# A mixture-of-experts layer on one core: the down bias added once per token at the end, the final combine inside the expert stage, and empty lanes left out of the gather

**Profile.** How to read it: one execution, slowest core, us unless ns; L and a number is a source line. 1 busy time by engine, 2 the same in 40 slices (tenths; PEclk the granted TensorE clock), 3 DMA queues, 4 the chain that set the end, 5 groups by cost and what they waited for, 6 DMA issues and landing times. The chain is left out here.

```text
span 1910.4 us, 28484 instructions
## 1 busy us (share of the span) xinstructions
PE 1731.0 (91%) x10507; PEld 1301.9 (68%) x10507; DVE 1462.1 (77%) x1348; ACT 1040.9 (54%) x943; POOL 308.2 (16%) x220
## 2 busy tenths in 40 slices
PE   5999999857978739999999999999999999999991
PEld 2446666426953437888888888888888888888871
DVE  3643444467654538999999999999999999999983
ACT  3112222333312417777777777777777777777760
POOL 0000000005001010322222222222222222222110
PEclk7999999668988859999999999999999999999996
DMA  9584111210023188999999999999999999999944
GB/s 355 239 293 147 39 51 73 91 29 15 13 104 105 67 305 318 367 382 378 387 381 377 387 380 374 387 383 378 380 389 376 385 384 372 390 382 375 389 158 157
DMA packets 114345, 522.48 MB, mean 273 GB/s; under 512 B 14236, under 2 KB 16582, under 8 KB 79176
## 3 DMA queue, kind: packets, MB, share of 16 engines
q1 hardware_dynamic: 101580, 483.53, 64.4%
q0 software_dynamic: 9360, 34.08, 7.1%
q10 hardware_dynamic: 3340, 3.95, 0.6%
HBM read 490.92 MB, written 30.57 MB: 273 GB/s over the span
## 5 line engine op out<-in xcount | busy, mean ns | idle before, releaser
L2097 DVE TENSOR_TENSOR ex_weights_lo<-weight_ring,ex_weights_hi 128x2048 fp32r<-128x2048 f32 x256 | 574.0, 2284 | 4.1 <-ACT ex_weights_hi L2035 0.8
L2035 ACT CAST ex_weights_hi<-weight_ring 128x2048 fp32r<-128x2048 f32 x256 | 487.2, 1914 | 119.3 <-PE banks L2206 91.3
L2185 PE MATMUL banks<-ex_weights_hi,ex_rows_hi_lo 128*128 128x512 f32 x2048 | 517.1, 395 | 3.3 <-ACT ex_weights_hi L2035 3.3
L2185 PEld LDWEIGHTS banks<-ex_weights_hi,ex_rows_hi_lo 128*128 128x128 f32 x2048 | 382.0, 189 | 87.8 <-issue 6.8
L2102 DVE TENSOR_TENSOR ex_weights_lo<-weight_ring,ex_weights_hi 128x2048 fp32r<-128x2048 f32 x128 | 293.2, 2294 | 52.6 <-ACT ex_weights_hi L2042 52.5
L2042 ACT CAST ex_weights_hi<-weight_ring 128x2048 fp32r<-128x2048 f32 x128 | 244.7, 1914 | 101.1 <-PE banks L2185 101.1
L2185 PE MATMUL banks<-ex_weights_lo,ex_rows_hi_lo 128*128 128x512 f32 x1024 | 274.8, 390 | 0.0
L2206 PE MATMUL banks<-ex_weights_hi,ex_rows_hi_lo 128*128 128x512 f32 x1024 | 259.2, 396 | 2.1 <-ACT ex_weights_hi L2042 2.1
L2206 PEld LDWEIGHTS banks<-ex_weights_hi,ex_rows_hi_lo 128*128 128x128 f32 x1024 | 191.3, 189 | 54.4 <-issue 13.2
L2185 PEld LDWEIGHTS banks<-ex_weights_lo,ex_rows_hi_lo 128*128 128x128 f32 x1024 | 192.5, 188 | 41.2
L2206 PE MATMUL banks<-ex_weights_lo,ex_rows_hi_lo 128*128 128x512 f32 x512 | 137.7, 391 | 0.0
(11 more groups left out here) (371 smaller groups left out, 1838.9 us busy)
## 6 DMA issues: line engine op xcount, KB each, us to landing
weight_ring<-in_moe_w_gu SPq DMA_DIRECT2D x256, 1024.0 KB, 10.9
weight_ring<-in_moe_w_down SPq DMA_DIRECT2D x128, 1024.0 KB, 10.8
weight_ring<-in_w_ada SPq DMA_DIRECT2D x8, 2048.0 KB, 7.6
weight_ring<-in_w_in SPq DMA_DIRECT2D x6, 2048.0 KB, 16.9
weight_ring<-in_w_ada SPq DMA_DIRECT2D x8, 1024.0 KB, 20.5
weight_ring<-in_cache_k SPq DMA_DIRECT2D x24, 256.0 KB, 3.1
weight_ring<-in_cache_v SPq DMA_DIRECT2D x24, 256.0 KB, 4.0
arena<-in_x_prompt SPq DMA_DIRECT2D x8, 512.0 KB, 17.8
```

Source lines behind the costliest of these rows:

```text
L2035: nc.scalar.copy(hi_of(i), raw_chunk(m, i)).then_inc(q["gu_hi"], 1)
L2097: V.tensor_sub(lo_of(i), raw_chunk(m, i), plain(hi_of(i))).then_inc(q["gu_lo"], 1)
L2185: last = T.matmul(m.bank[n], x[:, i, :], w[:, n * 512:(n + 1) * 512], start=False, stop=(i == GU - 1 and w is lo))
```

**Starting point.**

| what | value |
|---|---|
| median of 3 runs | 1918.68 us (1912.62 to 1919.42) |
| profiled execution | 1912.36 us, its span 1910.4 us |
| PE busy | 1731.0 us, 91% of the span |
| DVE busy | 1462.1 us, 77% |
| ACT busy | 1040.9 us, 54% |
| POOL busy | 308.2 us, 16% |
| moved by DMA | 522.48 MB, mean 273 GB/s |

**Reference program.**

```python
def moe_ffn(h, router_w, router_b, w_gu, b_gu, w_down, b_down):
    logits = xt @ router_w + router_b
    top_val, top_idx = lax.top_k(logits, TOP_K)
    top_w = jax.nn.softmax(top_val, axis=-1)
    ...
    def expert_block(args):
        e, toks = args
        gu = x_pad[toks] @ w_gu[e] + b_gu[e]
        gate = jnp.minimum(gu[:, :D_EXPERT], SWIGLU_LIMIT)
        up = jnp.clip(gu[:, D_EXPERT:], -SWIGLU_LIMIT, SWIGLU_LIMIT)
        act = (up + 1.0) * gate * jax.nn.sigmoid(gate * SWIGLU_ALPHA)
        return act @ w_down[e] + b_down[e]
    outs = lax.map(expert_block, (blk_e, slot_tok.reshape(n_blocks, blk)))
    y = jnp.zeros((n_tok + 1, D), jnp.float32).at[slot_tok].add(outs.reshape(-1, D) * slot_w[:, None])
    return y[:n_tok].reshape(B, T, D)
...
h2 = rms_norm(x, norm2_g) * (1.0 + sc2) + sh2
x = x + gt2 * moe_ffn(h2, router_w, router_b, moe_w_gu, moe_b_gu, moe_w_down, moe_b_down)
```

**Patch.** The down bias leaves the blocks: the two small matmuls that open the down banks go, and with them the load of the bias row and SyncE's wait for it; the first product of the down chunk opens the bank. In its place the routing stage makes a 32x520 table of each token's weight for each expert, and after the last block TensorE multiplies it, in ten float32 matmuls, with the 32x1024 down biases; VectorE multiplies that with the gate row and adds x2. The down bias no longer needs its three bf16 parts, so the routing stage splits 2048 columns of bias, not 3072.

The combine stage is gone. Its loads of x2 and of the gate row stand in SyncE's queue right after the last gate-and-up chunk is free, in the weight ring's space; the sums are loaded once GpSimd has seen its last add land, and multiply, add and store follow in the expert stage.

The gather gives an index above the bound to lanes without a token, and the bound leaves their rows out; `xg` is cleared once at the start. The first add to the sums, one of zeros ahead of the first gather, is gone, and in the first block the first four chunks are split before the gathered rows.

```diff
--- before.py
+++ after.py
@@ -1527,9 +1527,9 @@
...
             act.wait_ge(q["idx_mm"], 1)
             nc.scalar.copy(m.slot_weight[:, :], m.bank[0][:, BLOCKS:2 * BLOCKS]).then_inc(q["idx_done"], 1)
+            act.wait_ge(q["by_expert_psum"], 1)
+            nc.scalar.copy(m.token_weights, m.psum[0:EXPERTS, 512:512 + TOK])
...
+            link(V.tensor_mul(prod, hot, along(m.weights[:, :], EXPERTS)))
+            V.tensor_reduce(by_expert, prod.rearrange("p (t c) e -> p t e c", c=TOPK), AXX, ALU.add).then_inc(q["by_expert"], 1)
             dve.wait_ge(q["idx_mm"], 1)
             dve.wait_ge(q["idx_done"], 1)
             found = m.bank[0][:, 0:BLOCKS]
-            link(V.tensor_scalar(ocmp_f, found, -1.0, 0.0, ALU.add, ALU.max))
+            link(V.tensor_scalar(ocmp_f, found, 0.0, float(2 * ROWS), ALU.is_equal, ALU.mult))
+            link(V.scalar_tensor_tensor(ocmp_f, found, -1.0, ocmp_f, ALU.add, ALU.add))
...
+            pe.wait_ge(q["by_expert"], 1)
+            for t in range(NT + 1):
+                r = rows_of(t)
+                last = T.transpose(m.psum[0:EXPERTS, 512 + t * P:512 + t * P + r], by_expert[0:r, t, :], m.ident[0:r, 0:r])
+            last.then_inc(q["by_expert_psum"], 1)
...
-        a = sb("plain", 5 * D + D // 2)
+        a = sb("plain", 5 * D)
...
-        down_bias = a.take(D // 2, rows=GUP).bitcast(BF16)
+        w = Arena(m.wring)
+        x2 = w.take(NT + 1, D)
+        row_p = w.take(D)
+        row_s = w.take(D, rows=NB)
+        b_down = w.take(D, rows=EXPERTS)
+        total = w.take(NT + 1, D)
+        assert w.at <= GU * CH
...
-            def load_dn(b, e, bias_only=False):
-                sp.wait_ge(q["down_bias_free"], b + 1)
-                sp.dma_start(down_bias, bias_rows(e)[:, 2 * D:3 * D]).then_inc(q["down_bias_in"], 16)
-                if bias_only:
-                    return
+            def load_dn(b, e):
                 for i in range(DN):
                     sp.wait_ge(q["dn_lo"], DN * b + i + 1)
...
+            def last(b):
+                sp.wait_ge(q["gu_lo"], GU * (b + 2))
+
+            all_blocks(sp, first, body, last)
+            sp.dma_start(b_down, io["moe_b_down"][0]).then_inc(q["b_down_in"], 16)
+            sp.dma_start(row_p, m.mod_dram[NB:NB + 1, 5 * D:6 * D].broadcast_to([P, D])).then_inc(q["row_in"], 16)
+            sp.dma_start(row_s, m.mod_dram[0:NB, 5 * D:6 * D]).then_inc(q["row_in"], 16)
+            for t in range(NT + 1):
+                r = rows_of(t)
+                sp.dma_start(x2[0:r, t, :], m.x2_dram[t * P:t * P + r, :]).then_inc(x2_in[t], 16)
+            sp.wait_ge(q["sums_done"], 1)
+            for t in range(NT + 1):
+                r = rows_of(t)
+                sp.dma_start(total[0:r, t, :], m.sum_dram[t * P:t * P + r, :]).then_inc(total_in[t], 16)
+            for t in range(NT + 1):
+                r = rows_of(t)
+                sp.wait_ge(q["summed"], t + 1)
+                dst = io["y_prompt"][0, t * P:(t + 1) * P, :] if t < NT else io["y_sample"][:, 0, :]
+                sp.dma_start(dst, total[0:r, t, :]).then_inc(q["out"], 16)
+            sp.wait_ge(q["out"], 16 * (NT + 1))
 
...
-            nc.gpsimd.memset(y, 0.0).then_inc(q["ones_set"], 1)
+            nc.gpsimd.memset(xg, 0.0).then_inc(q["ones_set"], 1)
...
-                                             in_offset=bass.IndirectOffsetOnAxis(ap=idx, axis=0)).then_inc(q["xg_in"], 16)
+                                             in_offset=bass.IndirectOffsetOnAxis(ap=idx, axis=0), bounds_check=TOK - 1,
+                                             oob_is_err=False).then_inc(q["xg_in"], 16)
...
-            def add_rows(b):
-
-                pool.wait_ge(q["y_out"], 16 * (b + 1))
+            def add_rows(b, first=None):
+
+                if b is not first:
+                    pool.wait_ge(q["y_out"], 16 * b)
+                pool.sem_inc(q["y_free"], 1)
                 pool.wait_ge(q["y_copied"], b + 2)
-                add(nc.gpsimd.tensor_copy(sum_idx, m.sum_idx[:, bass.ds(b, 1)]), b + 2)
+                add(nc.gpsimd.tensor_copy(sum_idx, m.sum_idx[:, bass.ds(b, 1)]), b + 1)
 
             def stretch(b0, b1):
 
                 for b in range(3):
                     gather(b0 + b)
-                with pool.Fori(b0, b1 - 3) as b:
+                if b0 == 0:
+                    gather(3)
+                    add_rows(0, first=0)
+                with pool.Fori(max(b0, 1), b1 - 3) as b:
                     gather(b + 3)
                     add_rows(b)
                 for b in range(b1 - 3, b1):
                     add_rows(b)
-                pool.wait_ge(q["y_out"], 16 * (b1 + 1))
-
-            add(nc.gpsimd.tensor_copy(sum_idx, m.sum_idx[:, 0:1]), 1)
+                pool.wait_ge(q["y_out"], 16 * b1)
+
             stretch(0, EXPERTS)
             more = pool.value_load(m.more_expert[0:1, MORE:MORE + 1], min_val=0, max_val=MORE)
             with pool.If(more > 0):
                 stretch(EXPERTS, BLOCKS)
+            pool.sem_inc(q["sums_done"], 1)
 
...
-                act.wait_ge(q["y_out"], 16 * (b + 1))
+                act.wait_ge(q["y_free"], b + 1)
...
             def first(b, further):
+                gu_split(b, 0, 1, 2, 3)
                 xt_split(b)
-                gu_split(b, 0, 1, 2, 3)
...
+            dve.wait_ge(q["row_in"], 32)
+            gate_row = lambda t: (row_p if t < NT else row_s)[0:rows_of(t), :]
+            for t in range(NT + 1):
+                r = rows_of(t)
+                part = (gate, up)[t % 2][0:r, :]
+                dve.wait_ge(q["token_bias_mm"], t + 1)
+                if t >= 2:
+                    dve.wait_ge(q["x2_biased"], t - 1)
+                at = (0, 2, 6, 4, 0)[t] * 512
+                V.tensor_mul(part, m.psum[0:r, at:at + D], gate_row(t)).then_inc(q["biased"], 1)
+                dve.wait_ge(x2_in[t], 16)
+                dve.wait_ge(q["biased"], t + 1)
+                V.tensor_add(x2[0:r, t, :], x2[0:r, t, :], part).then_inc(q["x2_biased"], 1)
+            for t in range(NT + 1):
+                r = rows_of(t)
+                dve.wait_ge(total_in[t], 16)
+                V.tensor_mul(total[0:r, t, :], total[0:r, t, :], gate_row(t)).then_inc(q["gated"], 1)
+                dve.wait_ge(q["gated"], t + 1)
+                dve.wait_ge(q["x2_biased"], t + 1)
+                V.tensor_add(total[0:r, t, :], total[0:r, t, :], x2[0:r, t, :]).then_inc(q["summed"], 1)
 
...
-                pe.wait_ge(q["down_bias_in"], 16 * (b + 1))
                 pe.wait_ge(q["y_copied"], b + 1)
-                for n in range(2):
-                    last = T.matmul(m.bank[4 + n], ones3[0:GUP, :], down_bias[:, n * 512:(n + 1) * 512], start=True, stop=False)
-                last.then_inc(q["down_bias_free"], 1)
                 pe.wait_ge(q["actt_lo_done"], b + 1)
                 for i in range(DN):
...
-                                                start=False, stop=(i == DN - 1 and k == 1 and w is lo))
+                                                start=(i == 0 and k == 0 and x is act_lo), stop=(i == DN - 1 and k == 1 and w is lo))
...
+                pe.wait_ge(q["y_copied"], b + 2)
...
-def combine(nc, io, m):
...
+            pe.wait_ge(q["b_down_in"], 16)
...
+                if t == NT:
+                    pe.wait_ge(q["biased"], 1)
+                for n in range(2):
+                    done = T.matmul(bias_bank(t, n)[0:rows_of(t), :], m.token_weights[:, cols_of(t)],
+                                    b_down[:, n * 512:(n + 1) * 512], start=True, stop=True)
+                done.then_inc(q["token_bias_mm"], 1)
...
+        m.token_weights = small[0:EXPERTS, 600:600 + TOK]
...
-                  ("experts", experts), ("combine", combine)]
+                  ("experts", experts)]
```

More of the change, by code:

```diff
@@ L1529, in mix_and_route @@
         w = Arena(m.wring)
-        b_raw = w.take(3 * D, rows=EXPERTS)
-        b_rest = w.take(3 * D, rows=EXPERTS)
-        b_part = [w.take(3 * D // 2, rows=EXPERTS).bitcast(BF16) for _ in range(GUP)]
+        b_raw = w.take(2 * D, rows=EXPERTS)
+        b_rest = w.take(2 * D, rows=EXPERTS)
+        b_part = [w.take(D, rows=EXPERTS).bitcast(BF16) for _ in range(GUP)]
         a = Arena(m.arena)
@@ L1550, in mix_and_route @@
         prod = a.take((NT + 1) * TOPK, EXPERTS)
+        by_expert = a.take(NT + 1, EXPERTS)
         over = a.take(6, EXPERTS)
@@ L1569, in mix_and_route @@
                  "h2t_psum h2t_copied logit_mm logit_read top_done exp_done chosen_done rank_mm rank_read count_mm slots_done "
-                 "own x2_out blk_ready lane_ready idx_mm idx_done b_hi b_mid b_r1 b_r2 b_lo b_out ones_set").split()
+                 "own x2_out by_expert by_expert_psum blk_ready lane_ready idx_mm idx_done b_hi b_mid b_r1 b_r2 b_lo b_out ones_set").split()
         q = dict({n: sem(n) for n in names if n != "h2_out"}, h2_out=[sem(f"h2_out{i}") for i in range(2)])
@@ L1595, in _ @@
```

(30 more changed lines are left out.)

**After the run.**

| | before | after |
|---|---|---|
| median | 1916.71 us (4 runs, 1912.62 to 1919.42) | 1884.95 us (4 runs, 1883.22 to 1891.87) |
| profiled execution's span | 1910.4 us | 1882.9 us |

What follows compares the result with a forecast made beforehand. The prediction took TensorE, busy for all 1006 us of the middle blocks, as the bound. Its terms, 19 us (blocks) + 8 us (end) + 2 us (start), sum to 29 us, so 1890 us, with a range of 1880 to 1902 us.

Steps and rivals of the forecast that it cites:

- 19 us from the blocks: Expert stage's 32 blocks: removing the two bias matmuls from TensorE's path saves 0.6 us a block, 19 us in all.
- 8 us from the end: After the last add: barrier and clearing go (about 3 us), earlier sums and VectorE's second pass give about 5 us more.
- 2 us from the start: TensorE's 16.97 us wait for the first gather: no add ahead and chunks split during the wait save 2 us.
- 0.6 us was put: Per block: 0.53 us from the bias pair's start to the first down matmul, plus a little for the operand-type changeover.
- the strongest way to the other side: DMA or VectorE limits each block, skipped rows save nothing, end bias work outlasts the add: 1919 us; no change 0.05.
- leaving out empty lanes gives no time by itself: Gather in each block: skipping empty lanes takes up to 0.25 MB off a block's transfers, without saving time by itself.
- cover for the shorter blocks' higher rate: Expert blocks: the up to 0.25 MB skipped per block covers the higher rate that shorter blocks ask of the DMA.
- The other part of that counter-case: At the end: bias work at a low clock outlasts the wait for the add, so the tail stays as it is.
- nearly fit into the wait for the last add: At the end: bias matmuls and VectorE's ten operations for them nearly fit the add's wait, within the 8 us gain.

**Why the prediction was right in its sum, and where a term missed.**

The prediction said 1890 us with a range of 1880 to 1902 us, by three terms: 19 us from the blocks, 8 us from the end, 2 us from the start. The time came to 1884.95 us. The direction and the main cause were right. Of the terms, that of the end failed, and the other two were too small and made up for it. Between the two profiled spans the sum of 29 us became 27.5 us: the end fell 9.2 us short of its 8 us, the steady blocks gave 3.3 us more than their 19 us, the start 2.5 us more than its 2 us, the last block 2.4 us, nearly all of it from a clock that happened to stay high, and 0.5 us were lost ahead of the expert stage. That these misses nearly cancel is luck.

**The main cause: two small matmuls per block stood on TensorE's own path.** TensorE was busy without a gap in all of the long stretch of blocks, 1006 of 1006 us before and 1000 of 1000 us after. In a block, the two 3x512 bf16 bias matmuls were the only work of TensorE that the change took away, and the interval between two blocks' results fell from 35.773 to 35.033 us, 0.740 us. With that pair alone put back, on zeros and without its loads, the interval was 35.773 us again and the kernel took 1908.82 us against 1911.57 us of the kernel before on the same chip, a ratio of 0.9993 (0.9975 to 1.0011). Over the 30 intervals ahead of the last one, all at full clock, the pair is 22.3 us of the 27.5 us by which the two profiled spans differ.

**The size per block: 0.6 us was put, 0.74 us measured.** The prediction put the pair at the 0.53 us from its start to the first down matmul and a little for the changeover of operand types. The better reading is the whole stretch, from the first transpose to the first down matmul: 1.49 us with the pair and 0.80 us without, 0.69 us; the last 0.05 us I have not placed. Eight down matmuls in a row start 0.23 us apart, so two more of them would cost 0.45 us; the pair, with 3 rows and other operands, costs 0.74 us.

**The DMA, part of what the prediction called the strongest way to the other side, was not the limit.** Nor was VectorE, busy for 96% of the long stretch. The prediction said that leaving out empty lanes gives no time by itself. That held: with all rows gathered again the kernel moved 8.24 MB more, at a DMA share of 1.00 and 388 GB/s against 0.98 and 381, the interval stayed at 35.033 us and the kernel took 1886.3 us (ratio to before 0.9863, 0.9836 to 0.9889, beside 0.9843, 0.9811 to 0.9875 of the full change). The prediction also wanted these skipped bytes as cover for the shorter blocks' higher rate; they were not needed. The other part of that counter-case, bias work that outlasts the wait for the last add at a low clock, is what came about at the end.

**The step that failed: the end.** The prediction said that the ten bias products and VectorE's ten operations on them nearly fit into the wait for the last add of rows to the token sums, and that the end gains 8 us. From the last result's copy to the last store's issue it was 36.50 us and became 37.51 us. Half of the thought was right: without the stage boundary, the token sums are asked for 7.1 us after the last add's issue and no longer 13.4 us. But this gain was used up. TensorE's ten float32 products, at a granted clock of 0.50, took 17.5 us and ended 14 us after the sums were asked for; VectorE, which takes its bias work first, waited for the products of each of the five token tiles, and began with the sums 16.6 us after they were asked for. In a run that left out the ten products and VectorE's ten operations on them, the first sums were there after 3.6 us and the stretch was 24.63 us, so everything else at the end gained 11.9 us, more than the 8 us put. In a run with the ten products in one bf16 pass in place of float32 the stretch was 31.26 us. So the 12.9 us that the bias costs at the end are 6.3 us of TensorE's float32 products and 6.6 us that stay with bf16 products: VectorE's ten bias operations take 12.3 us, and start 5.7 us before the first sums would be there. The prediction never put a time on the ten products. The net trade of moving the bias is 22.3 us out of the steady blocks against 12.9 us at the end.

The Trainium skill, "FP8 and Floating Point Precision", section "TensorE Precision Notes", says that a true float32 product takes four passes through the array. The trace agrees: at the same granted clock of 0.50, a 512-column float32 product takes two instructions 0.85 us apart, 1.71 us, and the bf16 one 0.42 us.

**The start: 2 us were put, 4.5 us measured** from the stage's first memset to the first result's copy. The first gather is issued 2.32 us after that memset and no longer 4.39 us, since the add of zeros ahead of it is gone; TensorE can transpose 7.8 us after the issue and no longer 9.4 us. It is 7.8 us as well in a run that gathered all rows again, so the skipped rows don't make that difference; that the add of zeros was in flight before it is the likely reason, not a shown one. From the first transpose to the first gate-and-up matmul it takes 4.33 us and no longer 4.97 us, since the first weight chunks are split into their high and low parts before the gathered rows arrive: before, that matmul waited last for ScalarE's high part of a chunk, and after, for VectorE's low part of the rows. From there to the first result's copy it is 66.34 us and no longer 66.59 us. That is less than one bias pair, since the clock rose later: the first twelve gate-and-up matmuls took 4.84 us and not 4.40 us.

**The last block holds 2.3 us that the change did not bring.** Its interval was 18.06 us before and 15.66 us after. In this block TensorE stands still before the down matmuls, for 3.18 us after and for 0.48 and 2.11 us, with the pair between them, before. Then it works at half or at full clock. The busy time of the kernel before, then of the changed one (PE, PEld, DVE, ACT, POOL, then the granted clock, the DMA share and GB/s):

```profile
1857.00:1863.00 6.00, 5.88 (x14) 4.67 (x15) 5.99 (x3) 5.46 (x4) 0.00 (x0) 0.50 0.56 87
```

```profile
1831.00:1837.00 6.00, 5.85 (x25) 4.47 (x25) 6.00 (x3) 5.06 (x3) 0.00 (x0) 1.00 1.02 304
```

In the run that gathered all rows, with the same 3.18 us of idle time there, the last interval was 17.98 us, its first eight down matmuls taking 3.75 us and not 2.09 us; with the bias pair put back it was 17.98 us as well, with the bf16 products 15.66 us and with no bias at the end 15.65 us. So the pair's own share in this interval is within 0.1 us, and the rest is the clock, which fell in some runs and not in others.

**What to carry to other kernels.**

Where one engine is busy without a gap, price a small operation by the whole stretch around it, from the last large operation before to the first after, and multiply by the loop's count: here two tiny matmuls were 2% of each block. Work that is moved out of a loop to the end needs a price of its own there, by the engine's clock at that place, the kind of operands and the order in which the next engine takes it: float32 products at half clock and ten more VectorE operations gave back more than half of what the loop had gained. A DMA share near 1.00 is no proof that the DMA limits: add bytes and see whether the interval moves.

**What the runs showed that I had not expected.**

TensorE's clock stayed at half although TensorE was busy. The busy time of the changed kernel while the ten bias products ran (PE, PEld, DVE, ACT, POOL, then the granted clock, the DMA share and GB/s):

```profile
1848.00:1866.00 18.00, 17.44 (x20) 5.42 (x20) 10.32 (x9) 0.00 (x0) 0.00 (x0) 0.50 0.43 138
```

Its matmuls filled 17.44 of 18 us and the granted clock was 0.50, that is 1.2 GHz, for all of it. The float32 operands are not the reason. Earlier in the same trace, after 7.12 us of standing still, TensorE began float32 matmuls on 128 rows, at half clock 0.86 us apart like those of the bias:

```profile
580.42 9.98 PE L1811 MATMUL banks<-weight_ring,arena 128*128 128x512 f32 x19 [7.12 <-PEq L2366]
```

```profile
580.40:583.00 2.60, 2.58 (x3) 1.16 (x4) 0.86 (x3) 0.00 (x0) 0.19 (x1) 0.50 0.60 156
584.00:600.00 16.00, 16.00 (x38) 7.03 (x37) 4.68 (x4) 2.51 (x2) 4.05 (x1) 1.00 0.40 129
```

There the granted clock was 1.00 from 584 us on. What the rows show to differ is 32 rows of operands in place of 128; no run changes the rows alone, so that they are the cause is not shown. The Trainium skill, "TensorE: Matmul & The Clock Gate", section "What's actually happening", says that activity releases the throttle; in the stretch of the bias products 17.44 us of matmuls did not, and the measurement decides.

GpSimd takes longer to issue a gather with a bound. The instructions that read the gathered rows' source, of the changed kernel, then of the kernel with the gather of before in it (durations in ns, min/median/max):

```profile
L2027 POOL DMA_INDIRECT ex_plain<-h_rows,small x32: 1034/2891/2904, 700.3 to 1748.2; - x32
```

```profile
L2026 POOL DMA_INDIRECT ex_plain<-h_rows,small x32: 984/1018/1295, 701.0 to 1748.8; - x32
```

The bound, with the index above it for empty lanes, costs GpSimd 1.9 us per gather at the median. GpSimd has the time: it is busy for 305 us of the long stretch's 1000, and the interval between results is 35.033 us either way.
